# Linear attention: two score levels joined into one step over four parts of a block

### What is the reference?

```python
def step(state, inp):
    qi, ki, vi, gi = inp
    b = jnp.cumsum(gi, axis=-2)
    ...
    diff = b[:, :, :, None, :] - b[:, :, None, :, :]
    decay = jnp.exp(jnp.where(causal[:, :, None], diff, -jnp.inf))
    scores = jnp.einsum('bhik,bhjk,bhijk->bhij', qi, ki, decay)
    o = o_inter + jnp.einsum('bhij,bhjv->bhiv', scores, vi)
```

### What does the change do?

The levels of 64 and of 32 become one level 4. The chunk is seen as four parts of 32 tokens. The keys of part p (p = 0, 1, 2) are scaled to the end of part p, and meet all later queries of the chunk (96, 64 and 32 of them), which get a scaled version of their own for each p. The versions lie in `lev_q0`, 1536 columns in all; the keys fill 768 columns. The scores go to four banks: VectorE copies two of them to `gacc`, ScalarE the other two. The argument is made in step 7 and the product in step 8, as for level 4 before; the matmuls come after unit 10, and no level stands after unit 9. The keys' level moves from 6 to 5, and its product from step 10 to step 9.

```diff
@@ -41,8 +41,8 @@
 SUBLN_EPS = 1e-5
 INNER = 32
 MERGED = {2: 8, 3: 2}
-HALVED_LEVELS = {4: 64, 5: 32}
-KEYS_LEVEL = 6
+COARSE = 4
+KEYS_LEVEL = 5
 GLA_TAU = 16.0
 CHUNK = 128
 NCH = S // CHUNK
@@ -496,12 +496,21 @@
 
             return ((S0, S1), (O0, O1))[k % 2][m]
 
-        def level_tiles(k):
-
-            if k not in HALVED_LEVELS:
-                return [(INNER * b, INNER, 0, INNER + INNER // 2) for b in range(NCH)]
-            d = HALVED_LEVELS[k]
-            return [(r0, d, r0 + d, d) for r0 in range(0, P, 2 * d)]
+        def coarse_bank(t, m):
+
+            return ((S0, S1), (O0, O1))[t][m]
+
+        def coarse_parts():
+
+            return [(INNER * p, INNER * (p + 1), P - INNER * (p + 1), (0, 96, 160)[p]) for p in range(3)]
+
+        def coarse_queries():
+
+            return lev_q0[:, :].rearrange("p (g e) -> p g e", e=6 * INNER)
+
+        def coarse_keys():
+
+            return lev[:, COARSE % 2, :, :].rearrange("p t (c u s) -> p (t c) u s", u=4, s=INNER)[:, :, 0:3, :]
 
         def versions(t, k):
 
@@ -1165,18 +1174,29 @@
                 keys_of = gk if k == 1 else lev[:, k % 2, :, :]
                 for t in range(2):
                     for c in range(NCH):
-                        for r0, rows, k0, cols in level_tiles(k):
+                        for b in range(NCH):
+                            r0, cols = INNER * b, INNER + INNER // 2
                             for m in range(2):
                                 half, to = slice(64 * m, 64 * m + 64), level_bank(k, m)
-                                keys = slice(P * c + r0, P * c + r0 + rows)
+                                keys = slice(P * c + r0, P * c + r0 + INNER)
                                 at_ = cols * (NCH * t + c)
-                                if k in HALVED_LEVELS:
-                                    queries = lev[half, k % 2, t, P * c + k0:P * c + k0 + cols]
-                                else:
-                                    q0 = cols * (NCH * (NCH * t + c) + r0 // INNER)
-                                    queries = LEV_Q[k % 2][half, q0:q0 + cols]
-                                last = pe.matmul(to[r0:r0 + rows, at_:at_ + cols], keys_of[half, t, keys], queries,
-                                                 start=True, stop=True)
+                                q0 = cols * (NCH * (NCH * t + c) + b)
+                                last = pe.matmul(to[r0:r0 + INNER, at_:at_ + cols], keys_of[half, t, keys],
+                                                 LEV_Q[k % 2][half, q0:q0 + cols], start=True, stop=True)
+                last.then_inc(lev_done, 1)
+
+            def coarse_level():
+
+                pe.wait_ge(lev_ready, w.next(lev_ready))
+                pe.wait_ge(lev_read, COARSE - 1)
+                for t in range(2):
+                    for c in range(NCH):
+                        for r0, k0, cols, q0 in coarse_parts():
+                            for m in range(2):
+                                half, at_ = slice(64 * m, 64 * m + 64), 6 * INNER * (NCH * t + c) + q0
+                                last = pe.matmul(coarse_bank(t, m)[r0:r0 + INNER, P * c + k0:P * c + P],
+                                                 lev[half, COARSE % 2, t, P * c + r0:P * c + r0 + INNER],
+                                                 lev_q0[half, at_:at_ + cols], start=True, stop=True)
                 last.then_inc(lev_done, 1)
 
             for n in range(5, 12):
@@ -1198,8 +1218,10 @@
                     last.then_inc(gv_turned, 1)
                 if n == 5:
                     pe.wait_ge(g_evac, 6)
-                elif n < 11:
+                elif n < 9:
                     level(n - 5)
+                elif n == 10:
+                    coarse_level()
             pe.wait_ge(lev_read, 5)
             pe.wait_ge(gacc_spread, NCH)
             pe.wait_ge(gv_evac, w.next(gv_evac, times=2))
@@ -1209,7 +1231,7 @@
                 pe.wait_ge(lev_ready, w.next(lev_ready))
                 for t in range(2):
                     for c in range(NCH):
-                        last = pe.transpose(TB[t][:, P * c:P * c + P], lev[:, 0, t, P * c:P * c + P], ident[:, :])
+                        last = pe.transpose(TB[t][:, P * c:P * c + P], lev[:, KEYS_LEVEL % 2, t, P * c:P * c + P], ident[:, :])
                 last.then_inc(kb_turned, 1)
 
             def turn_outputs(c):
@@ -1821,12 +1843,12 @@
             def level_exp(k):
 
                 act.wait_ge(lev_arg, w.next(lev_arg))
-                keys, queries = lev[:, k % 2, :, :], LEV_Q[k % 2]
+                keys, queries = coarse_keys() if k == COARSE else lev[:, k % 2, :, :], LEV_Q[k % 2]
                 if k == 1:
                     odd = queries[:, :].rearrange("p (g e) -> p g e", e=INNER + INNER // 2)[:, :, INNER:]
                     act.activation(odd, odd, ACT.Exp, scale=1.0 / GLA_TAU).then_inc(lev_exp, 1)
                     return
-                if k in MERGED:
+                if k in MERGED or k == COARSE:
                     act.activation(queries[:, :], queries[:, :], ACT.Exp, scale=1.0 / GLA_TAU).then_inc(lev_exp, 1)
                 act.activation(keys, keys, ACT.Exp, scale=1.0 / GLA_TAU).then_inc(lev_exp, 1)
 
@@ -1854,8 +1876,16 @@
                         rows = slice(INNER * b, INNER * b + INNER)
                         act.activation(gacc[rows, :, :].rearrange("p h (c s) -> p (h c) s", s=P)[:, :, INNER * b:INNER * b + INNER],
                                        inner[rows, :, :, :].rearrange("p m g s -> p (m g) s"), ACT.Copy).then_inc(gacc_spread, 1)
-                if n < 10:
+                if n < 9:
                     level_exp(n - 3)
+                if n == 10:
+                    act.wait_ge(lev_done, COARSE)
+                    for m in range(2):
+                        for r0, k0, cols, _ in coarse_parts():
+                            rows = slice(r0, r0 + INNER)
+                            last = act.activation(gacc[rows, 2 * m + 1, :].rearrange("p (c s) -> p c s", s=P)[:, :, k0:P],
+                                                  coarse_bank(1, m)[rows, :].rearrange("p (c s) -> p c s", s=P)[:, :, k0:P], ACT.Copy)
+                    last.then_inc(lev_read, 1)
                 if n == 5:
                     act.activation(gstate[:, :, :, :].rearrange("p a b q -> p (a b q)"), ones[:, 0:1].broadcast_to([P, S]),
                                    ACT.Copy, scale=0.0).then_inc(gacc_clear, 1)
@@ -2606,11 +2636,6 @@
                 last.then_inc(b_ready, 1)
             dve.wait_ge(b_ready, w.next(b_ready, times=2))
 
-            def halves(t, n, h):
-
-                v = t.rearrange("p t (b s) -> p (t b) s", s=2 * h)
-                return v[:, :, 0:h], v[:, :, h:2 * h], v[:, :, h - 1:h].broadcast_to([P, 2 * S // (2 * h), h])
-
             def quarters(t, s):
 
                 return t.rearrange("p t (g e) -> p (t g) e", e=4 * s)
@@ -2643,16 +2668,18 @@
                     dve.tensor_tensor(keys.rearrange("p t (u s) -> p (t u) s", s=s),
                                       b1[:, :, s - 1:s].broadcast_to([P, 2 * S // s, s]), b1, ALU.subtract).then_inc(lev_arg, 1)
                     return
-                h = HALVED_LEVELS[k]
-                b0, b1, ref = halves(gb[:, :, :], k, h)
-                e0, e1, _ = halves(keys, k, h)
-                dve.tensor_tensor(e0, ref, b0, ALU.subtract)
-                dve.tensor_tensor(e1, b1, ref, ALU.subtract).then_inc(lev_arg, 1)
+                b4 = quarters(gb[:, :, :], INNER)
+                for r0, k0, cols, q0 in coarse_parts():
+                    dve.tensor_tensor(coarse_queries()[:, :, q0:q0 + cols], b4[:, :, k0:P],
+                                      b4[:, :, k0 - 1:k0].broadcast_to([P, 2 * NCH, cols]), ALU.subtract)
+                parts = b4.rearrange("p g (u s) -> p g u s", s=INNER)[:, :, 0:3, :]
+                dve.tensor_tensor(coarse_keys(), parts[:, :, :, INNER - 1:INNER].broadcast_to([P, 2 * NCH, 3, INNER]), parts,
+                                  ALU.subtract).then_inc(lev_arg, 1)
 
             def level_mul(k):
 
                 keys = lev[:, k % 2, :, :]
-                dve.wait_ge(lev_exp, w.next(lev_exp, times=(2 if k in MERGED else 1)))
+                dve.wait_ge(lev_exp, w.next(lev_exp, times=(2 if k in MERGED or k == COARSE else 1)))
                 if k == KEYS_LEVEL:
                     dve.tensor_tensor(keys, keys, gk[:, :, :], ALU.mult).then_inc(lev_ready, 1)
                     return
@@ -2671,25 +2698,23 @@
                         at_ += (4 - v) * s
                     dve.tensor_tensor(keys, keys, gk[:, :, :], ALU.mult).then_inc(lev_ready, 1)
                     return
-                h = HALVED_LEVELS[k]
-                e0, e1, _ = halves(keys, k, h)
-                k0, _, _ = halves(gk[:, :, :], k, h)
-                _, q1, _ = halves(gq[:, :, :], k, h)
-                dve.tensor_tensor(e0, e0, k0, ALU.mult)
```

(27 more changed lines are left out.)

### Where does the old version spend its time?

One profiled execution on the slowest core, in us unless ns is written; L12 is line 12 of the kernel. 1 busy time (PEld: TensorE's weight loads), 2 busy tenths in 40 slices (PEclk: granted clock), 3 DMA queues, 4 the chain that ended last, 5 costly groups with the idle time before them and its releaser, 6 DMA issues.

```text
span 1352.5 us, 19803 instructions
## 1 busy us (share of the span) xinstructions
PE 1342.3 (99%) x7070; PEld 1097.9 (81%) x7070; DVE 873.0 (65%) x1473; ACT 597.5 (44%) x994; POOL 57.4 (4%) x119
## 2 busy tenths in 40 slices
PE   9999999999999999999999999999999999999999
PEld 7877777778988888888888688777898888888887
DVE  6677666678787777775346996866576656664221
ACT  5455545553553223323223666766364444443121
POOL 0000000000001122111000000000000000000000
PEclk9999999999999999999999999999999999999999
DMA  6222222213225555555443222111222223224332
GB/s 211 94 79 71 71 79 77 78 64 125 81 88 179 193 194 195 196 191 179 121 128 106 74 76 79 63 63 63 79 75 93 93 98 104 93 93 117 98 89 89
DMA packets 42873, 146.59 MB, mean 108 GB/s; under 512 B 5568, under 2 KB 6080, under 8 KB 42816
## 3 DMA queue, kind: packets, MB, share of 16 engines
q1 hardware_dynamic: 34848, 119.85, 27.4%
q0 software_dynamic: 7824, 25.70, 5.6%
q10 hardware_dynamic: 144, 0.26, 0.1%
HBM read 143.69 MB, written 2.10 MB: 108 GB/s over the span
## 4 chain that ended last, share of the span: by engine, by line
PE 89%; DVE 5%; ACT 4%; issue 1%; DMA 1%; SPq 0%; DVEq 0%; ACTq 0%; POOLq 0%
PE bank L693 59%; PE bank L888 14%; PE bank L711 4%; PE bank L827 3%; PE bank L914 2%; PE bank L1007 2%; PE bank L953 1%; PE bank L935 1%; DVE w_lo L2021 1%; PE bank L956 1%; ACT w_hi L1378 1%; ACT probs_dil L1481 1%; DMA xT<-in_x 0%; PE bank L1178 0%; DVE xT L2528 0%
## 5 line engine op out<-in xcount | busy, mean ns | idle before, releaser
L2021 DVE TENSOR_TENSOR w_lo<-raw,w_hi 128x1024 fp32r<-128x1024 f32 (+1 forms) x223 | 266.6, 1196 | 153.4 <-ACT w_hi L1378 152.5
L1378 ACT ACTIVATE w_hi<-raw 128x1024 fp32r<-128x1024 f32 (+1 forms) x223 | 230.6, 1035 | 285.5 <-PE bank L693 262.0
L693 PE MATMUL bank<-h_hi,w_hi 128*128 128x512 f32 x864 | 341.3, 395 | 2.5 <-DVE h_lo L2572 1.3
L693 PE MATMUL bank<-h_hi,w_lo 128*128 128x512 f32 x864 | 336.6, 390 | 0.0
L693 PE MATMUL bank<-h_lo,w_hi 128*128 128x512 f32 x864 | 336.4, 389 | 0.0
L693 PEld LDWEIGHTS bank<-h_hi,w_hi 128*128 128x128 f32 x864 | 162.2, 188 | 40.7 <-issue 4.1
L693 PEld LDWEIGHTS bank<-h_hi,w_lo 128*128 128x128 f32 x864 | 162.2, 188 | 34.5
L693 PEld LDWEIGHTS bank<-h_lo,w_hi 128*128 128x128 f32 x864 | 162.3, 188 | 33.3 <-issue 0.7
L693 PE MATMUL bank<-f_hi,w_lo 128*128 128x512 f32 x352 | 136.9, 389 | 0.0
L693 PE MATMUL bank<-f_hi,w_hi 128*128 128x512 f32 x352 | 136.9, 389 | 0.0
L693 PE MATMUL bank<-f_lo,w_hi 128*128 128x512 f32 x352 | 136.9, 389 | 0.0
(11 more groups left out here) (398 smaller groups left out, 1915.0 us busy)
## 6 DMA issues: line engine op xcount, KB each, us to landing
raw<-in_w_up SPq DMA_DIRECT2D x66, 512.0 KB, 3.2
ada<-in_w_ada POOLq DMA_DIRECT2D x96, 256.0 KB, 3.2
raw<-in_w_mix SPq DMA_DIRECT2D x47, 512.0 KB, 3.2
raw<-in_w_down SPq DMA_DIRECT2D x32, 512.0 KB, 3.5
raw<-in_w_in SPq DMA_DIRECT2D x24, 512.0 KB, 3.3
raw<-in_w_gate SPq DMA_DIRECT2D x22, 512.0 KB, 3.3
raw<-in_w_out SPq DMA_DIRECT2D x16, 512.0 KB, 3.3
raw<-in_w_down SPq DMA_DIRECT2D x16, 384.0 KB, 3.4
```

Source lines behind the costliest of these rows:

```text
L693: last = pe.matmul(to[:, :], wt[:, slot, k, :], act_[:, rhs0 + k, :], start=(k == first and n == 0), stop=(k == K - 1 and n == 2))
L1378: act.activation(w_hi[:, s, k0:K, :], raw[:, s, k0:K, :], ACT.Copy).then_inc(hi_ready[s], 1)
L2021: dve.tensor_tensor(w_lo[:, s, k0:K, :], raw[:, s, k0:K, :], w_hi[:, s, k0:K, :].bitcast(F32), ALU.subtract).then_inc(split_ready[s], 1)
```

### What were the times without the change?

| what | value |
|---|---|
| median of 3 runs | 1354.36 us |
| the profiled execution | 1354.2 us |
| its span | 1352.5 us |
| PE (TensorE matmul) busy | 1342.3 us, 99% |
| DVE (VectorE) busy | 873.0 us, 65% |
| ACT (ScalarE) busy | 597.5 us, 44% |
| granted TensorE clock, all 40 slices | 0.9 or more |
| chain that ended last, by engine | PE 89%, DVE 5%, ACT 4% |

### What did the forecast say?

TensorE was taken to set the loop's end, with VectorE nearly as full and its queue holding the weight splits. Waits of 0.95 and 1.5 less 0.35 saved gave 2.1 us more: 1356.4 us, range 1354.6 to 1358.0.

### Did it help?

Change in run time: +0.17%.

The changed kernel took 1356.88 us, the median of 20 runs (1355.77 to 1359.28); the kernel before, run 20 times beside it, took 1354.5 us. The ratio is 1.0017 with a 95% interval of 1.0011 to 1.0023: 2.4 us slower, clear of the noise and inside 0.2%.

The account below looks back on a forecast made before the run.

Parts of the forecast that it names:

- Where VectorE's work went: VectorE, steps 7 and 8: the joined argument takes 2.69 us instead of 1.21, 1.48 more; the product grows by as much.
- The two waits: TensorE ahead of units 9 and 10: it waits about 0.95 us and 1.5 us for weight splits that end later.
- The saving on TensorE: The joined level takes about 1.4 us on TensorE where the two levels took 1.08 and 0.69, saving 0.35 us.
- The sum: Both waits less the TensorE saving, 0.95 + 1.5 - 0.35 = 2.1 us more, all on the chain of waits.
- The strongest way to the slower side: Joined level's parts on TensorE don't overlap: 3.3 us, 1.9 more than assumed, so 1358.3 us; slower by over 0.2% got 27%.
- The copies: Both engines' copies of the joined scores out of the banks fit under unit 11.

Follow-up runs that it names:

- run 20: Not a label but a count: the kernel before, unchanged, was run 20 times beside the changed kernel; it took 1354.5 us.

### Why was the prediction right?

**The main cause.** The change made the kernel 2.4 us slower because it put more VectorE work ahead of two weight splits, and TensorE, which is busy 99% of the span, stood still for both. (A split is VectorE's writing of the low part of the weights of one projection unit; the unit's 24 large matmuls can't start before it.) The split for unit 9 began at 807.70 us instead of 805.96 and the split for unit 10 at 814.81 instead of 811.75, 1.5 and 2.8 us later without the 0.23 us by which the two profiled executions differ ahead of the change. TensorE waited 1.06 us ahead of unit 9 and 1.44 us ahead of unit 10. With the same joined level and only those two splits moved ahead of its argument and product, the kernel took 1353.8 us against 1354.4 before and 1356.88 with the change: all of it came back. With the old levels and only two VectorE products of no use added ahead of the same splits, it took 1356.05 us, 1.65 more than before.

**Where VectorE's work went: right.** The forecast was that the argument and the product of the joined level would each grow by about 1.48 us, priced by the 1536 columns of level 3 and by three quarters of a 1024-column operation. The argument went from 1.21 to 2.67 us, 1.46 more, and the product from 1.20 (809.34 to 810.54 in the kernel before) to 2.68 (811.00 to 813.68), 1.48 more. The split for unit 10 was forecast to end near 815.9 us and ended at 816.04.

```profile
809.34 0.69 DVE L2678 TENSOR_TENSOR lev<-lev,gk 128x512 f32<-128x512 f32 x1
...
810.54 0.69 DVE L2649 TENSOR_TENSOR lev<-gb 128x512 f32<-128x512 f32 x1
```

**The two waits: right in place, a little short in size.** Forecast were 0.95 and 1.5 us. The trace's brackets give 1.06 and 1.44, but a bracket starts at the modelled end of the last matmul, and matmuls that follow each other overlap. From start to start the step at unit 10 is 1.82 us (814.36 to 816.18) where 0.23 is usual, so 1.59 us were lost there. At unit 9, the start came 2.43 us after that of level 3 (806.63 to 809.06); in the kernel before it came 1.31 after (806.35 to 807.66): 1.12 lost. Together 2.71 us instead of the 2.45 of the forecast.

```profile
806.35 1.38 PE L1178 MATMUL bank<-lev_q,lev 64*32 64x48 f32 x128
807.66 0.50 PE L693 MATMUL bank<-h_hi,w_hi 128*128 128x512 f32 x1
```

Two things make most of the 0.26. The forecast let the first matmul start as the split ended; it started 0.14 us later at both units (808.92 to 809.06, 816.04 to 816.18), which lengthens the first wait. And the forecast's own figures give 1.58 for the second wait (808.7 + 7.28 - 814.4), which it put at 1.5.

**The saving on TensorE: mis-sized.** The step was that the joined level takes 1.4 us instead of the 1.77 of the two levels, so 0.35 saved. The 1.4 was called an estimate from the 1.08 us of level 4, but its working isn't given; in proportion to the columns of the longest part (96 for 64) it would have been 1.62. That it took 1.44 us is in part luck. And with the waits gone TensorE went from unit 9 to unit 11 in 12.54 us instead of 13.12: 0.58 saved. The missing 0.25 stands in the units: units 9 and 10, with a level behind each, take 5.69 and 5.67 us in the chain of the kernel before, and back to back they take 11.10 with the waits gone, not 11.36. One place less where small matmuls stand between large ones is a saving that the levels' own durations don't show. The second of these units and the one after it, in the chain of the kernel before:

```profile
814.49 5.67 PE bank L693 x24
...
820.85 5.70 PE bank L693 x24
```

**The sum.** 2.71 - 0.58 = 2.13 us, where the forecast had 2.1: the two errors are of one size and cancel, which is luck. The medians differ by 2.4 us. The spans of the two profiled executions differ by 2.6, of which 0.23 stands ahead of the change's place; where the last 0.2 us arise wasn't traced.

**The waits aren't separate terms.** The forecast worked out both splits' ends from one queue, but then added two waits, as if each were a loss of its own. With only the first split moved ahead of the argument, the first wait vanished, the second grew to 2.75 us, and the kernel got slower, 1358.24 us (part of that is the clock, see the last section). With only the second moved ahead of the product it took 1354.98 us. What set the end was the total of VectorE work ahead of the last split that TensorE had to wait for.

**The strongest way to the slower side** was that the parts of the joined level would run one after another, in 3.3 us by the time that level 4 took for a column. The whole level took 1.44 us, under half of that, so the parts did run beside each other.

**The copies** were forecast to fit under unit 11, and did: VectorE's six ended at 826.00 us and ScalarE's six at 825.80, while unit 11 ran to 829.0. What it is worth that ScalarE takes half of them isn't shown: a kernel with all copies on one engine was not tried.

### What carries over to other kernels?

An engine that is busy 65% over the span can be full where the change acts: read its timeline in that stretch, and ask what else stands in its queue behind the work that grows. Where work grows ahead of something that the bottleneck waits for, move that something ahead of it; here moving two weight splits turned a loss of 2.4 us into none. Size a wait from start to start of the waiting engine, and treat waits on one queue as one: where the last wait still stands behind all of the queue's work, shortening the first only lengthens the last.

### What was not expected of the hardware?

TensorE lost its clock after a single wait of 2.75 us, and kept it through waits of 1.06 and 1.44 us. In the kernel with only the first split moved, the granted clock was 1.00 up to 817.5 us, then fell to 0.50, the 1.2 GHz level, and was back at 1.00 by 821.5; unit 10 took 7.33 us instead of 5.69. The clock fell about 1.2 us after the engine had gone back to work (816.66 us; the first slow matmul starts at 817.93), so part of the price of the wait appears in the matmuls behind it and not in the idle time. In the changed kernel the clock was 1.00 on both sides of the 1.44 us wait. The fall itself is read from one trace. The other 7 runs of that kernel were not traced, but have mean clocks of 0.998 or 0.999 as well, and all 8 took 1357.68 to 1358.69 us. That the wait is the cause is inferred: of the six kernels' traces only this one has a wait of TensorE longer than 1.44 us, and only this one has a granted clock below 1.00 while TensorE still had work. Single runs of the other kernels have a mean clock of 0.997; none of those was traced, and where they lose it stays open.

The Trainium skill, "TensorE: Matmul & The Clock Gate", section "Wait — 56ns, not 53.3ns?", gives start to start 426.7 ns for back-to-back matmuls of 512 columns at 1.2 GHz and 215.7 ns at 2.4 GHz. The trace agrees at the lower level (0.42 us) and is slower at the upper one (0.23 us). Here each matmul has a weight load of its own, and no run shows whether that makes the difference.
